# Row counts of the small products on the own token tile

## What was changed

The third token tile is used at its full 128 rows. `v_tok` and `k_tok` get zeros in the third tile once, on GpSimd, after the log gates (whose temporary buffer shares their memory), and `sc_own` gets them on VectorE at the start. The products then read all 128 rows. As the sample's product now sums over the own tokens' rows too, ScalarE copies only rows 32 to 40 of a turned key's third tile, so that the others stay zero. ScalarE waits for the zeros before its first copy to `v_tok`.

```diff
-        sc_own = sb("sc_own", [OWN, 4, OWN])
+        sc_own = sb("sc_own", [P, 4, OWN])
...
+                elif name == "log":
+
+                    pool.wait_ge(log_made, 2)
+                    pool.memset(v_tok[:, 2, :], 0.0)
+                    pool.memset(k_tok[:, :, 2 * P:3 * P], 0.0).then_inc(own_rows_zeroed, 1)
...
-                small(o, v_tok[0:OWN, 2, cols], sc_own[:, h, :], True, False)
+                small(o, v_tok[:, 2, cols], sc_own[:, h, :], True, False)
...
-                rows = slice(OWN_P, OWN)
...
-                    ins = small(W[:, :], k_tok[rows, tile, 2 * P:3 * P], v_tok[rows, 2, :])
+                    ins = small(W[:, :], k_tok[:, tile, 2 * P:3 * P], v_tok[:, 2, :])
...
-                        ins = small(W[:, cols], k_tok[rows, v, 2 * P:3 * P], v_tok[rows, 2, cols])
+                        ins = small(W[:, cols], k_tok[:, v, 2 * P:3 * P], v_tok[:, 2, cols])
...
+                if (u, j) == (0, 0):
+                    act.wait_ge(own_rows_zeroed, 1)
                 act.activation(v_tok[:, 0:2, cols], TB[:, 0:2 * P].rearrange("p (a b) -> p a b", b=P), ACT.Copy)
...
-                act.activation(k_tok[0:OWN, j, 2 * P:3 * P], W[0:OWN, 2 * P:3 * P], ACT.Copy).then_inc(free["W"], 1)
+                rows = slice(OWN_P, OWN)
+                act.activation(k_tok[rows, j, 2 * P:3 * P], W[rows, 2 * P:3 * P], ACT.Copy).then_inc(free["W"], 1)
...
-                dve.tensor_reduce(sc_own[:, u, :], sc_lv[:].rearrange("p a b -> p b a"), mybir.AxisListType.X, ALU.add)\
+                dve.tensor_reduce(sc_own[0:OWN, u, :], sc_lv[:].rearrange("p a b -> p b a"), mybir.AxisListType.X, ALU.add)\
...
+            dve.memset(sc_own[:], 0.0)
```

More of the change, by code:

```diff
@@ L444, in gated_merge_step @@
         size_made, soft_made, log_made, g_made = (sem(n) for n in ("size_made", "soft_made", "log_made", "g_made"))
-        zeroed = sem("zeroed")
+        zeroed, own_rows_zeroed = sem("zeroed"), sem("own_rows_zeroed")
         mean_made, guess_made = sem("mean_made"), sem("guess_made")
```

## What the kernel has to compute

```python
scores = jnp.einsum('bhtk,bhsk,bhtsk->bhts', qc, kc, decay)
o = o_inter + jnp.einsum('bhts,bhsv->bhtv', scores, vc)
s_new = s * jnp.exp(a_last[:, :, 0, :, None]) + jnp.einsum(
    'bhsk,bhsv->bhkv', kc * jnp.exp(a_last - a), vc)
```

## Baseline

| what | value |
|---|---|
| time, median of 3 runs | 1192.76 us (1189.6 to 1249.21) |
| the profiled execution: its time, its span | 1189.61 us, 1187.8 us |
| TensorE busy | 1034.1 us, 87% |
| VectorE, ScalarE busy | 906.0 us, 760.4 us |
| 120 to 340 us: TensorE busy, DMA share | 218.83 us, 0.83 |
| 340 to 700 us: TensorE busy, DMA share | 356.42 us, 0.88 |
| 800 to 1187 us: TensorE busy, DMA share | 279.43 us, 0.96 |
| last log gate on VectorE (L1428) | 75.17 us, for 1.25 us |
| first copy to `v_tok` on ScalarE (L959) | 81.32 us |
| GpSimd: scaling of 128x224 (L617), copy of 128x128 (L622), mean | 1283 ns, 282 ns |

### One profiled run, no edit

The page is one execution under the profiler, slowest core; times in us unless marked ns, Lnnn a source line. Parts: engine busy times, 40 slices in busy tenths (PEclk is TensorE's granted clock), DMA queues, the critical chain, the costliest instruction groups (busy, mean ns, idle before and its releaser), DMA issues.

```text
span 1187.8 us, 15631 instructions; the slowest of 8 cores (1180.6 to 1187.8 us)
## 1 busy us (share of the span) xinstructions
PE 1034.1 (87%) x6234; PEld 788.6 (66%) x6234; DVE 906.0 (76%) x927; ACT 760.4 (64%) x730; POOL 116.3 (10%) x150
## 2 busy tenths in 40 slices
PE   5989999999999999999999988687777777586776
PEld 4977878887888888888888865354444444354443
DVE  5679576756689688689779888787877878777775
ACT  6686565666566566566566577686766666666564
POOL 1012101110011211212212100001000000000000
PEclk9999999999999999999999999999999999998988
DMA  9878698888979799879878999999999999999995
GB/s 279 269 230 267 215 289 270 269 267 251 298 253 326 251 290 313 293 241 294 288 265 274 293 292 338 328 338 335 337 342 337 338 340 323 336 328 336 335 329 166
DMA packets 52024, 349.25 MB, mean 294 GB/s; under 512 B 6114, under 2 KB 6515, under 8 KB 11504
## 3 DMA queue, kind: packets, MB, share of 16 engines
q1 hardware_dynamic: 48960, 338.24, 87.1%
q0 software_dynamic: 2992, 10.01, 2.5%
HBM read 341.61 MB, written 6.62 MB: 293 GB/s over the span
## 4 chain that ended last, share of the span: by engine, by line
PE 43%; DMA 24%; DVE 17%; ACT 9%; issue 4%; POOL 2%; SPq 0%; DVEq 0%; ACTq 0%
DMA raw<-weights 23%; DVE w_lo L1173 12%; ACT w_hi L928 7%; PE acc L690 7%; PE acc L691 7%; PE acc L692 7%; PE acc L713 6%; PE acc L714 6%; PE outs L667 4%; PE scored L667 3%; PE sums L667 1%; DMA work<-x_t 1%; POOL tots L607 1%; POOL k L598 1%; DVE suffix L1203 0%
## 5 line engine op out<-in xcount | busy, mean ns | idle before, releaser
L1173 DVE TENSOR_TENSOR w_lo<-raw,w_hi 128x2048 fp32r<-128x2048 f32 x316 | 725.6, 2302 | 218.8 <-ACT w_hi L928 216.2
L928 ACT ACTIVATE w_hi<-raw 128x2048 fp32r<-128x2048 f32 x316 | 602.7, 1912 | 197.8 <-DMA raw<-weights 159.0
L690 PE MATMUL acc<-a_parts,w_hi 128*128 128x264 f32 x880 | 255.0, 290 | 5.8 <-DVE w_lo L1173 5.8
L691 PE MATMUL acc<-a_parts,w_hi 128*128 128x264 f32 x880 | 250.7, 285 | 0.0
L692 PE MATMUL acc<-a_parts,w_lo 128*128 128x264 f32 x880 | 250.5, 285 | 0.0
L713 PE MATMUL acc<-w_hi,own_h 128*80 128x512 f32 x416 | 167.9, 404 | 15.2 <-DVE w_lo L1173 12.7
L690 PEld LDWEIGHTS acc<-a_parts,w_hi 128*128 128x128 f32 x880 | 167.2, 190 | 12.5 <-DVE w_lo L1173 8.1
L713 PE MATMUL acc<-w_hi,own_a 128*80 128x512 f32 x320 | 131.2, 410 | 49.9 <-DVE w_lo L1173 46.9
L691 PEld LDWEIGHTS acc<-a_parts,w_hi 128*128 128x128 f32 x880 | 167.3, 190 | 0.6
L692 PEld LDWEIGHTS acc<-a_parts,w_lo 128*128 128x128 f32 x880 | 166.4, 189 | 0.0
L714 PE MATMUL acc<-w_lo,own_h 128*80 128x512 f32 x416 | 163.3, 392 | 0.0
(11 more groups left out here) (226 smaller groups left out, 975.5 us busy)
## 6 DMA issues: line engine op xcount, KB each, us to landing
raw<-weights SPq DMA_DIRECT2D x316, 1024.0 KB, 7.9
raw<-weights SPq DMA_DIRECT2D x12, 256.0 KB, 8.0
work<-x_t SPq DMA_DIRECT2D x4, 528.0 KB, 9.7
st<-state_gla POOLq DMA_DIRECT2D x4, 512.0 KB, 11.7
gla_prompt<-ps POOLq DMA_DIRECT2D x8, 256.0 KB, 6.8
gla_sample<-st POOLq DMA_DIRECT2D x4, 512.0 KB, 8.9
st<-state_hgrn POOLq DMA_DIRECT2D x4, 256.0 KB, 7.1
hgrn_prompt<-ps POOLq DMA_DIRECT2D x4, 256.0 KB, 7.7
```

The costliest lines, as they stand in the source:

```text
L690: pe.matmul(sums, hi[:, cols], a_hi[:, kt, :], start=kt == 0, stop=False)
L691: pe.matmul(sums, hi[:, cols], a_lo[:, kt, :], start=False, stop=False)
L928: act.activation(w_hi[:, i % PART_N, :], raw_of(i), ACT.Copy).then_inc(hi_made, 1)
L1173: dve.tensor_tensor(w_lo[:, i % PART_N, :], raw_of(i), w_hi[:, i % PART_N, :].bitcast(F32), ALU.subtract).then_inc(lo_made, 1)
```

## Timing with the edit

Change in run time: -1.0%.

The kernel with the change takes 1179.28 us (median of 19 runs, 1175.15 to 1212.56) against 1191.6 us for the kernel before (median of 19 runs, 1187.65 to 1278.82). The ratio is 0.9899, with a 95% interval of 0.9882 to 0.9915: 12.0 us less, 10.1 to 14.1 (1191.6 times what the ratio lacks to 1). The longest times are of runs in which the cores of a die ran at a lower clock, and the ratio leaves these runs out. The profiled execution took 1179.3 us, its slowest core spans 1177.5 us.

A forecast was written before the change was run, and what follows sets the result against it. TensorE was taken as the limit between 120 and 735 us. Output stages (5 to 6.4 us) and state stages (2.1 us) summed to 7 to 8.5 us, giving 1185 us, 7.5 below 1192.76, range 1178 to 1192.

The forecast's parts named there:

- the price of a change of row counts: Output stages: about 0.2 us for a lone one, 0.155 each for four in a row at 120 us.
- TensorE sets the pace between 120 and 735 us, so time taken there comes off the end.: Small products, 120 to 735 us: TensorE is the limit, busy 356.42 of 360 us from 340 to 700 us.
- The weight stream has room.: From 340 to 700 us, DMA share 0.88: weights can follow and merely start their own full stretch earlier.
- The product ahead of a stage that forms outputs pays 0.09 us.: Instruction ahead of the 40-row pair in an output stage: 0.32 us instead of its neighbours' 0.23, 0.09 more.
- The pair of instructions on 40 rows takes 0.11 us more than an ordinary pair.: Output stage: 0.34 us, 0.11 more than two 128- or 96-row products at 0.117 each; 32 stages give 5 to 6.4.
- A state stage pays 0.16 us (GLA) or 0.21 us (HGRN2).: State stages with 8-row products: 0.10 more plus 0.06 behind in eight, 0.21 in four narrow ones; 2.1 us in all.
- The fills are hidden.: Two GpSimd fills, 1,024 columns, after 76.4 us, needed at 81.3: 2.3 us and hidden, or 5.9 costing about 1 us.
- The scenario that had led to a slower kernel: Fills take 11.6 us, ScalarE stands about 7 us, 128-row products give nothing back: 1199 us; slower by over 2%: 0.02.

## Afterwards

### Why the prediction was right in its mechanism and short in its size

The prediction was 1185 us, 7.5 us less than the kernel before, in a range of 1178 to 1192. The measured time is 1179.28 us, 12.0 us less and only 1.3 us inside the range. The prediction took the price of a change of row counts from distances between starts, without a reason for it; the reason comes from the traces and runs after it.

The main cause of the measured 12.0 us is that products on 40 and on 8 rows stood between products on 128. Each change of row counts kept TensorE from loading the next weights under the running product, and with the zero rows no such change is left in these stages. Four observations show it. With the products on 64 rows, and all fills, waits and copies of the change kept, the kernel took 1194.32 us against 1194.98 without the change on the same chip. With 96 rows it took 1182.38 there, 11.4 us less. In the kernel without the change, the same 8-row products merely put in turn with the 128-row ones made the kernel 5.3 us slower, 0.38 us for each added pair of changes. And in the kernel before, the weight load of a 40-row product starts at the same time as the product (197.35 us both), while after the change the load starts 0.22 us ahead of it (196.21 and 196.43).

The Trainium skill, TensorEngine Tiling (Array Packing), section Key Properties, says that changing the array's tiling mode, not just the tile, drains TensorE; its section Available Configurations lists row modes of 128, 64 and 32. The runs agree as far as they go: 64 rows behaved like 40 and 8 (no gain), and 96 like 128 (11.4 us gained). No run shows the mode itself. By the same skill, TensorE: Matmul & The Clock Gate, section Step-by-step: what each phase is for, TensorE pulls weight loads ahead of running products, and the time of a load goes by its columns and not by its rows. The first half is what the loads after the change show. The second held here for a load's own length (in these stages 184 ns at the median on 40 or 8 rows, 188 to 192 on 128). What the small row counts cost was the loads' start, and with it their neighbours' time.

Point by point:

- *TensorE sets the pace between 120 and 735 us, so time taken there comes off the end.* Right up to about 700 us. The last output products start 11.5 us earlier in the mean of the cores, and so do the last state products; the time fell by 12.0. From 700 to 735 us TensorE was busy for only 29.49 of 35 us before, at a DMA share of 0.97.
- *The weight stream has room.* Right in the main: its share of the DMA engines between 340 and 700 us went from 0.88 to 0.89. But TensorE stood idle a little longer after the change, mostly for its weights: 3.5 us instead of 2.2 in the mean of the cores between the last GLA state stage and the last output stage. Whether the change causes this is not shown, as the 64-row kernel, which gains nothing, has 3.3 us there.
- *The product ahead of a stage that forms outputs pays 0.09 us.* Right: from 0.32 back to 0.22.
- *The pair of instructions on 40 rows takes 0.11 us more than an ordinary pair.* This term was mis-sized, and it is the step that failed. The pair was compared with two of the neighbouring 128-row instructions, 0.117 us each. But these stand in a run that goes at the pace of its weight loads: after the change the four loads start at 196.54 and the next at 196.99, and the products at 196.57 and 197.02. The pair comes first in the stage, behind a product with 512 columns, and its load can be hidden there: after the change it takes 0.14 us, not 0.235. It paid 0.20 us. A lone GLA output stage gave back 0.32 us, from 1.57 to 1.25, where 0.2 had been taken; output stages in a row at 120 us gave 0.21 each, where 0.155 had been taken. The medians over the eight cores add up to about 9.1 us for 32 output stages, instead of 5 to 6.4.
- *A state stage pays 0.16 us (GLA) or 0.21 us (HGRN2).* Mis-sized in the same way: 0.35 us at the median of the cores in nine of the twelve stages, and 0.39 in the three GLA ones with a 264-column product behind them. In one GLA stage the four 128-row products ahead of the 8-row pair paid 0.10 as well (1.90 us to 1.80), and the pair with what stands behind it fell from 1.34 to 1.10. Twelve stages make about 4.4 us instead of 2.1. Together that is 13.5 us of TensorE time, against 12.0 in the time. One state stage (0.35 us) lies behind 700 us, where the weights set the pace, and 1.3 us are as much as the longer idle time above; 13.5 also lies within the interval of 10.1 to 14.1.
- *The fills are hidden.* Right, and with more room than estimated: two times 0.5 us, done 3.8 us before they were needed. The scenario that had led to a slower kernel, fills at 11.6 us, did not arise.
- Done one at a time, 128 rows in the output stages alone gave 7.5 us, and in the state stages alone 2.0 us (0.5 to 3.6). That the two do not quite add up to the whole is inside their intervals; whether there is an effect of having both was not measured apart. The 2.0 us alone are barely clear of nothing.

### What to carry to other kernels

Where TensorE sets the pace, look in its timeline for products that sum over 64 rows or fewer between products on 128, and for weight loads that start together with their product instead of ahead of it. Filling the operands with zeros to more than 64 rows (80, 96 and 128 showed no step here), or putting the products on few rows next to each other, adds no TensorE instruction. Each change there and back cost 0.2 to 0.4 us here. The zeros took two fills of 0.5 us on GpSimd and one on VectorE, once. Price such a stage from its neighbourhood as it would be with the load hidden, not from the mean of a run of equal instructions: that mean has load time in it.

### What the runs showed that had not been expected

- The step is all or nothing, and lies between 64 and 80 rows; the prediction had not asked where. 64 rows gave 0.32 and 0.34 us for the product ahead and the pair, like 40 rows; 96 gave 0.23 and 0.14, like 128.
- A change there and back costs more in a run of short products (0.38 us each, with 128-column products on both sides) than the 0.2 us read from the output stages beforehand.
- The price is paid by the neighbours too: the four 512-column products ahead of an 8-row pair took 1.90 us, and 1.80 once the pair had 128 rows.
- GpSimd fills 512 float32 columns on 128 partitions in 0.53 us, about 1 ns a column, where its scaling took 1283 ns for 224 columns, 5.7 ns a column.
